# Layer norm sums in two steps through TensorE's four column groups, with a ScalarE copy between

### What does this kernel compute?

```python
def layer_norm(x, g, b):
    xf = x.astype(jnp.float32)
    mu = jnp.mean(xf, axis=-1, keepdims=True)
    var = jnp.mean(jnp.square(xf - mu), axis=-1, keepdims=True)
    return ((xf - mu) * lax.rsqrt(var + LN_EPS) * g.astype(jnp.float32) + b.astype(jnp.float32)).astype(x.dtype)
...
        x = layer_norm(ALPHA * x + gate[:, None, :] * m, p['ln_g'][i, 0], p['ln_b'][i, 0])
        shift, scale, gate = mods[:, i, 1, 0], mods[:, i, 1, 1], mods[:, i, 1, 2]
        h = modulate(x, shift, scale)
        f, fb = conv_ffn(h, ffn_buf[i], p['ffn_w_up'][i], p['ffn_conv_w'][i], p['ffn_conv_b'][i], p['ffn_w_down'][i])
        x = layer_norm(ALPHA * x + gate[:, None, :] * f, p['ln_g'][i, 1], p['ln_b'][i, 1])
```

### Which lines change?

Each sum is formed in two steps. The eight chunks are multiplied with ONES[:, 0:32] (128 x 32) into four groups of 32 output partitions of one bank, two chunks for each group, in the order 0, 2, 4, 6, 1, 3, 5, 7. ScalarE copies the bank to PS with a factor of 32, and one full product with ONES adds the four groups. The partial sums of a mean use the variance's bank and those of a variance the mean's. GpSimd's additions (`mean_sum`, `square_sum`) are gone, and its splitting of units stands without them. The new steps are placed between halves of other products (`between`), one centering is split into halves, and the order on ScalarE and VectorE is changed at some places. In the diff the semaphores' names and GpSimd's last three calls are left out.

```diff
@@ -204,8 +204,6 @@
         MB = [(0, 1, 6)] + [(3, 2, 6)] * 3
         VB = [(3, 4, 7)] + [(4, 5, 7)] * 3
         TB = (0, 1, 6, 7)
-        MADD = [(1, 1, 1)] + [(1, 1, 0)] * 3
-        VADD = [(1, 1, 0)] + [(1, 0, 0)] * 3
         V0, V1 = ROWS[:, 0, 0:NT], ROWS[:, 1, 0:NT]
         HF = XRAW
...
@@ -526,27 +524,6 @@
                         pool.wait_ge(s, v + step * a)
                         split_unit(lo + q + 12 * a, (lo + q) % 4)
 
-            def mean_sum(li, t):
-
-                c = slice(TH * t, TH * (t + 1))
-                if li:
-                    pool.wait_ge(s_dev, LD_[li] + 16 * t + 16 + 4 + 2)
-                else:
-                    pool.wait_ge(s_row, 6)
-                if li or t:
-                    pool.wait_ge(s_mean, 3 * li + t)
-                pool.tensor_tensor(PS[:, :], X[:, 0:2, c], X[:, 2:4, c], ALU.add)
-                pool.drain()
-                if li:
-                    pool.wait_ge(s_dev, LD_[li] + 16 * t + 16 + 6 + 2)
-                pool.tensor_tensor(PS[:, :], PS[:, :], X[:, 4:6, c], ALU.add).then_inc(s_msum, 1)
-
-            def square_sum(li, t):
-
-                q = SQS[li]
-                pool.wait_ge(s_sq, 2 * (3 * li + t) + 1)
-                pool.tensor_tensor(q[:, 0:2], q[:, 0:2], q[:, 2:4], ALU.add).then_inc(s_vsum, 1)
-
             def residual(li):
 
                 pool.wait_ge(s_h, 3 * li + 3)
@@ -558,18 +535,7 @@
 
             def layer_norm(li, n):
 
-                mean_sum(li, 0)
-                square_sum(li, 0)
-                if li:
-                    straight(n, n + 2)
-                    mean_sum(li, 1)
-                else:
-                    mean_sum(li, 1)
-                    straight(n, n + 1)
-                    mean_sum(li, 2)
-                    square_sum(li, 1)
-                    straight(n + 1, n + 2)
-                straight(n + 2, n + 4)
+                straight(n, n + 4)
                 residual(li)
 
 
...
@@ -833,9 +796,11 @@
             for i in range(U_GLU - 4):
                 up_unit(N_GLU + i, i % 4, UP_GLU + i)
 
-            def third(o, slot, t):
+            def third(o, slot, t, between=None):
 
                 for k in range(KC):
+                    if between and k == KC // 2:
+                        between()
                     wh = WH[:, slot, 128 * k:128 * (k + 1)]
                     wl = WL[:, slot, 128 * k:128 * (k + 1)]
                     hh, hl = HH[:, k, TH * t:TH * (t + 1)], HL[:, k, TH * t:TH * (t + 1)]
@@ -863,44 +828,45 @@
                     pe.wait_ge(s_dev, d + i + 1)
                     down_item(BK[6 + i % 2][:, 0:TH], slot, g0, i // KC, i % KC)
 
-            def mean(li, t):
-
-                b = BK[MB[li][t]][:, 0:TH]
-                ks = range(KC)
-                if MADD[li][t]:
-                    pe.wait_ge(s_msum, sum(sum(r) for r in MADD[:li]) + sum(MADD[li][:t + 1]))
-                    for i in range(2):
-                        pe.matmul(b, ONES[:, :], PS[:, i, :], start=i == 0, stop=False)
-                    ks = range(6, KC)
+            def part_count(li, t, var):
+                return 2 * (3 * li + t) + var + 1
+
+            def mean_part(li, t):
+
                 if li == 0:
                     pe.wait_ge(s_row, 8 + 2 * t)
                 elif t < 2:
                     pe.wait_ge(s_dev, LD_[li] + 16 * t + 24 + 2)
                 else:
                     pe.wait_ge(s_xr, li + 1)
-                for k in ks:
-                    m = pe.matmul(b, ONES[:, :], X[:, k, TH * t:TH * (t + 1)], start=k == 0, stop=k == KC - 1)
-                m.then_inc(s_mean, 1)
-
-            def variance(li, t):
-
-                b = BK[VB[li][t]][:, 0:TH]
-                q = SQS[li]
-                add = VADD[li][t]
-                if not add:
-                    pe.wait_ge(s_sq, 2 * (3 * li + t) + 1)
-                    for k in range(4):
-                        pe.matmul(b, ONES[:, :], q[:, k, :], start=k == 0, stop=False)
-                pe.wait_ge(s_sq, 2 * (3 * li + t) + 2)
-                for k in range(4, KC):
-                    m = pe.matmul(b, ONES[:, :], q[:, k, :], start=bool(add) and k == 4, stop=not add and k == KC - 1)
-                if add:
-                    pe.wait_ge(s_vsum, sum(sum(r) for r in VADD[:li]) + sum(VADD[li][:t + 1]))
-                    for k in range(2):
-                        m = pe.matmul(b, ONES[:, :], q[:, k, :], start=False, stop=k == 1)
-                m.then_inc(s_var, 1)
-
-            def last_glu(t, lo, hi):
+                for k in (0, 2, 4, 6, 1, 3, 5, 7):
+                    g = k // 2
+                    m = pe.matmul(BK[VB[li][t]][32 * g:32 * (g + 1), 0:TH], ONES[:, 0:32], X[:, k, TH * t:TH * (t + 1)],
+                                  start=k % 2 == 0, stop=k % 2 == 1, skip_group_check=True)
+                m.then_inc(s_part, 1)
+
+            def mean_sum(li, t):
+
+                pe.wait_ge(s_pev, part_count(li, t, 0))
+                pe.matmul(BK[MB[li][t]][:, 0:TH], ONES[:, :], PS[:, 0, :], start=True, stop=True).then_inc(s_mean, 1)
+
+            def variance_part(li, t):
+
+                pe.wait_ge(s_cent, 2 * (3 * li + t) + 2)
+                for h in range(2):
+                    pe.wait_ge(s_sq, 2 * (3 * li + t) + h + 1)
+                    for k in (4 * h, 4 * h + 2, 4 * h + 1, 4 * h + 3):
+                        g = k // 2
+                        m = pe.matmul(BK[MB[li][t]][32 * g:32 * (g + 1), 0:TH], ONES[:, 0:32], SQS[li][:, k, :],
+                                      start=k % 2 == 0, stop=k % 2 == 1, skip_group_check=True)
+                m.then_inc(s_part, 1)
+
+            def variance_sum(li, t):
+
+                pe.wait_ge(s_pev, part_count(li, t, 1))
+                pe.matmul(BK[VB[li][t]][:, 0:TH], ONES[:, :], PS[:, 1, :], start=True, stop=True).then_inc(s_var, 1)
+
+            def last_glu(t, lo, hi, between=None):
 
                 ev = 3 * (UP_GLU + 12)
                 for i in range(lo, hi):
@@ -909,23 +875,23 @@
                         pe.wait_ge(s_ev, ev - 6 + 3 * i + t + 1)
                     elif t:
                         pe.wait_ge(s_ev, ev + 4 * (t - 1) + i + 1)
-                    third(BK[(t, 3 + t, 6, 7)[i]][:, 0:TH], i, t).then_inc(s_up, 1)
+                    third(BK[(t, 3 + t, 6, 7)[i]][:, 0:TH], i, t, between).then_inc(s_up, 1)
 
             def glu_tail():
 
                 last_glu(0, 0, 4)
                 last_glu(1, 0, 1)
                 pe.wait_ge(s_ev, 3 * (UP_GLU + 12) + 4)
-                mean(0, 0)
-                last_glu(1, 1, 3)
-                variance(0, 0)
-                last_glu(1, 3, 4)
+                mean_part(0, 0)
+                last_glu(1, 1, 2, lambda: mean_sum(0, 0))
+                last_glu(1, 2, 3)
+                last_glu(1, 3, 4, lambda: variance_part(0, 0))
+                variance_sum(0, 0)
                 last_glu(2, 0, 1)
                 pe.wait_ge(s_ev, 3 * (UP_GLU + 12) + 8)
-                mean(0, 1)
-                last_glu(2, 1, 3)
-                variance(0, 1)
-                last_glu(2, 3, 4)
+                mean_part(0, 1)
+                last_glu(2, 1, 2, lambda: mean_sum(0, 1))
+                last_glu(2, 2, 4)
 
             def tail(li, up_done, a, b):
 
@@ -950,18 +916,27 @@
                 items(b, 16, 0, 0, 8)
                 items(a, 24, 2, 0, 4)
                 pe.wait_ge(s_ev, 3 * up_done)
-                mean(li, 0)
-                items(a, 24, 2, 4, 8)
+                mean_part(li, 0)
+                items(a, 24, 2, 4, 6)
+                mean_sum(li, 0)
+                items(a, 24, 2, 6, 8)
                 items(b, 32, 1, 0, 4)
-                variance(li, 0)
-                items(b, 32, 1, 4, 8)
-                items(b, 40, 2, 0, 6)
-                mean(li, 1)
-                items(b, 40, 2, 6, 8)
+                variance_part(li, 0)
+                items(b, 32, 1, 4, 6)
+                variance_sum(li, 0)
+                items(b, 32, 1, 6, 8)
+                items(b, 40, 2, 0, 2)
+                mean_part(li, 1)
+                items(b, 40, 2, 2, 4)
+                mean_sum(li, 1)
+                items(b, 40, 2, 4, 8)
                 if li == 3:
-                    variance(li, 1)
-                    mean(li, 2)
-                    variance(li, 2)
+                    variance_part(li, 1)
+                    variance_sum(li, 1)
+                    mean_part(li, 2)
+                    mean_sum(li, 2)
+                    variance_part(li, 2)
+                    variance_sum(li, 2)
 
             def first_two(li, n0, u0):
 
@@ -972,16 +947,17 @@
                         pe.wait_ge(s_xn, 2 * (3 * li + 2))
                     for q in range(2):
                         pe.wait_ge(s_unit, n0 + q + 1)
-                        third(BK[3 * q + t][:, 0:TH], (n0 + q) % 4, t).then_inc(s_up, 1)
+                        between = (lambda: variance_part(li, 1), lambda: mean_sum(li, 2))[q] if t == 0 else None
```

(68 more changed lines are left out.)

### Where does the old version spend its time?

The page is one execution under the profiler, slowest core; times in us unless marked ns, Lnnn a source line. Parts: engine busy times, 40 slices in busy tenths (PEclk is TensorE's granted clock), DMA queues, the critical chain, the costliest instruction groups (busy, mean ns, idle before and its releaser), DMA issues.

```text
span 2573.7 us, 39432 instructions
## 1 busy us (share of the span) xinstructions
PE 2444.9 (95%) x15940; PEld 2337.5 (91%) x15940; DVE 1641.2 (64%) x2224; ACT 643.2 (25%) x1255; POOL 1041.8 (40%) x526
## 2 busy tenths in 40 slices
PE   5897979998999999999999999998999999999996
PEld 2786879988999999999988999997999999999995
DVE  7785953366566666667775344657577666666675
ACT  2222531145222222222224101115322122212223
POOL 3323004455444444444434534343744344444430
PEclk8898989999999999999999999999999999999998
DMA  8687951110111111111111211110111111111102
GB/s 315 225 294 259 301 193 52 46 38 23 44 50 50 50 50 50 42 50 42 49 33 31 66 40 52 50 33 25 58 50 42 50 50 42 50 50 42 42 25 74
DMA packets 79070, 200.95 MB, mean 78 GB/s; under 512 B 27328, under 2 KB 35264, under 8 KB 77760
## 3 DMA queue, kind: packets, MB, share of 16 engines
q1 hardware_dynamic: 61952, 155.83, 17.8%
q10 hardware_dynamic: 16960, 42.80, 4.8%
HBM read 177.47 MB, written 21.14 MB: 77 GB/s over the span
## 4 chain that ended last, share of the span: by engine, by line
PE 84%; DVE 7%; ACT 3%; DMA 2%; DVEq 2%; issue 1%; ACTq 0%; POOL 0%; SPq 0%; POOLq 0%
PE bank L618 18%; PE bank L620 18%; PE bank L619 18%; PE bank L853 8%; PE bank L855 7%; PE bank L854 7%; DMA ADA<-in_wada 2%; PE bank L896 1%; PE bank L598 1%; PE bank L842 1%; PE bank L844 1%; PE bank L843 1%; ACT XRAW L1207 1%; PE bank L893 1%; DVE X L1775 1%
## 5 line engine op out<-in xcount | busy, mean ns | idle before, releaser
L618 PE MATMUL bank<-HH,WH 128*128 128x344 f32 x3024 | 974.2, 322 | 4.4 <-DVE HL L1644 3.6
L619 PE MATMUL bank<-HL,WH 128*128 128x344 f32 x3024 | 968.5, 320 | 0.0
L620 PE MATMUL bank<-HH,WL 128*128 128x344 f32 x3024 | 968.5, 320 | 0.0
L439 POOL TENSOR_TENSOR WH<-RAW,ZERO 128x1024 fp32r<-128x1024 f32 x188 | 381.5, 2029 | 1276.1 <-PE bank L620 696.1
L618 PEld LDWEIGHTS bank<-HH,WH 128*128 128x128 f32 x3024 | 570.4, 189 | 15.2 <-issue 9.0
L620 PEld LDWEIGHTS bank<-HH,WL 128*128 128x128 f32 x3024 | 570.6, 189 | 0.0
L619 PEld LDWEIGHTS bank<-HL,WH 128*128 128x128 f32 x3024 | 570.4, 189 | 0.0
L441 POOL TENSOR_TENSOR WL<-RAW,WH 128x1024 fp32r<-128x1024 f32 x188 | 532.7, 2833 | 14.7
L1723 DVE SCALAR_TENSOR_TENSOR X<-bank,MOD,X 128x344 f32<-128x344 f32 (+1 forms) x480 | 274.2, 571 | 343.2 <-PE bank L855 240.7
L853 PE MATMUL bank<-GH,WH 128*128 128x344 f32 x1248 | 407.9, 327 | 8.2 <-DVE X L1747 8.0
L855 PE MATMUL bank<-GH,WL 128*128 128x344 f32 x1248 | 400.3, 321 | 0.0
(11 more groups left out here) (309 smaller groups left out, 2286.4 us busy)
## 6 DMA issues: line engine op xcount, KB each, us to landing
RAW<-in_wstream SPq DMA_DIRECT2D x188, 512.0 KB, 3.3
ADA<-in_wada ACTq DMA_DIRECT2D x40, 1024.0 KB, 5.8
s_pack<-PKA SPq DMA_DIRECT2D x8, 1344.0 KB, 6.2
PKB<-s_pack SPq DMA_DIRECT2D x12, 512.0 KB, 5.5
PKB<-s_pack SPq DMA_DIRECT2D x8, 576.0 KB, 4.7
XRAW<-in_xT SPq DMA_DIRECT2D x8, 516.0 KB, 16.5
X<-in_xT SPq DMA_DIRECT2D x1, 4128.0 KB, 13.4
out_yT<-X SPq DMA_DIRECT2D x3, 1376.0 KB, 5.6
```

The source lines that it names most:

```text
L439: pool.tensor_tensor(WH[:, slot, :], RAW[:, slot % 2, :], bc(ZERO[:, :], [128, 1024]), ALU.add).then_inc(s_hi, 1)
L618: pe.matmul(o, wh, hh, start=k == 0, stop=False)
L619: pe.matmul(o, wh, hl, start=False, stop=False)
L620: m = pe.matmul(o, wl, hh, start=False, stop=k == KC - 1)
```

### How long did it take before?

| what | before |
|---|---|
| time, median of 3 runs (lowest to highest) | 2574.35 us (2573.57 to 2574.95) |
| the profiled execution: its own time / its span | 2575.94 us / 2573.7 us |
| mean granted TensorE clock | 0.977 |
| busy: TensorE products / VectorE / ScalarE / GpSimd | 2444.9 / 1641.2 / 643.2 / 1041.8 us |
| chain that ended last, by engine | PE 84%, DVE 7%, ACT 3%, DMA 2%, DVEq 2% |
| first norm, 545 to 606 us: TensorE products busy, clock | 48.19 of 61 us, 0.92 |
| second norm, 1347 to 1392 us: TensorE products busy, clock | 38.79 of 45 us, 0.96 |
| last norm, 2535 to 2574 us: TensorE products busy, clock | 18.47 of 39 us, 0.81 |

### What was predicted before the run?

The prediction took the serial chain at the end of the four layer norms as the bound, not TensorE's total work. Gains of 3 us for each middle norm, 4 last and 4 first made 14 us: 2560.5 us, range 2551 to 2570.

### What happened to the run time?

Slower: a run takes 0.76% more time than it did.

The changed kernel takes 2593.16 us (median; 2592.75 to 2596.46), the kernel before 2574.53 us beside it: a ratio of 1.0076, with a 95% interval of 1.0058 to 1.0093, so it is 18.6 us slower. The profiled execution took 2592.75 us, with a span of 2591.0 us.

The account below looks back on a forecast made before the run.

Parts of the forecast that it names:

- The price of the column groups: On TensorE, in each sum: first steps about 1.35 us plus a full product of about 0.58 us, 1.9 instead of 4.6 us.
- only the chain counts: At each norm's end TensorE waits for h, so some 40 us less TensorE work over 24 sums doesn't count by itself.
- the second variance leaves the path: In the two middle norms: the second third's variance no longer stands in the chain, about 3 us gained for each norm.
- The last norm: In the last of the four layer norms: 4 us gained, where the mean also comes earlier.
- The first norm: In the first of the four layer norms: 4 us gained, as its gated rows finish earlier.
- The way to the other side: ScalarE's in-order queue delays copies, TensorE stands inside split products, each norm ends 1.5 us later: 2580 us; chance of slower 0.06.

### Why was the prediction wrong?

The main cause of the slowdown is VectorE's new order in the two middle norms: the low part of the first third's h, which the next phase's first products need, is formed behind the centering of the second third. TensorE stood 5.95 us there in each of the two, and the two norms became 9.8 and 9.3 us longer. With that order put back alone the changed kernel took 2579.45 us instead of 2593.16, and with the new order put alone into the kernel before that one took 2591.69 us instead of 2574.5. It is shown from both sides. Of the 13.7 us that come back, 9.7 are the low part's place and 4.0 the splitting of the centering (2583.44 us with the low part ahead and the centering still split).

- **The price of the column groups was right.** It was said that eight fp32 products of 344 columns take about 1.35 us and the second step 0.58 us. In the trace the first steps stand at 1.30 us from start to start of the next instruction (1318.07 to 1319.37 us), where eight full ones would take 4.6 us, and the second step at 0.58 us. The Trainium skill, on its page "TensorE: Matmul & The Clock Gate", section "Why this matters for your kernels", says that products with few output columns run side by side, each on its own column group; the trace agrees for fp32.
- **That only the chain counts was right.** With the two-step sums alone (all orders and places as before), TensorE's products are busy 27.8 us less (some 40 were forecast) and the kernel 3.4 us faster (0.9978 to 0.9998 of before).
- **The step that failed: "In the middle norms the second variance leaves the path (about 3 us)", 3 us of gain for each middle norm.** They lost 9.8 and 9.3 us. The forecast had no term for VectorE's order, though the diff moves the centering ahead of the low part, and the first product of the next phase waits for the low part. Before, the low part had 1.2 us to spare: it ended at 1353.37 us and the product began at 1354.57 us. The new order alone, put into the kernel before, made it end 7.2 us later, and TensorE stood 5.96 us. Of the 7.2 us 1.5 are GpSimd's: begun behind its split of a unit, the low part took 3.08 us instead of 1.58 (3.48 us in the changed kernel). So it became what the phase waits for, and the variance, now in the middle of that product, waits with it. The term was also too large by itself: with the two-step sums alone the middle norms gained 1.6 and 0.8 us.
- **The last norm: 4 us of gain were forecast, 0.9 us were lost.** From the second third's squares to its deviation it was 6.33 us before (2537.47 to 2543.80) and is 6.25 us now (2554.72 to 2560.97); with the two-step sums alone, where the centering isn't split, it was 5.69 us (2532.97 to 2538.66). So the sums save 0.6 us there, and most of it goes back to the split. The mean came later, not earlier: from its first product to the centering the second third took 2.51 us before (2533.27 to 2535.78) and takes 4.51 us now (2548.59 to 2553.10), with two items between its steps.
- **The first norm: 4 us of gain were forecast, 6.8 us were measured.** It owes that to the moves: with the two-step sums alone that norm took 75.4 us, against 75.7 before and 68.9 with everything. The centering of the second third, moved ahead on VectorE, starts 19.2 us after that of the first instead of 25.6 us.
- **The way to the other side had the wrong engine.** TensorE standing in the product it was to do meanwhile was named, but with ScalarE's queue as the reason, and 1.5 us for each norm. TensorE waits only 3.4 us for copies in the whole changed kernel. With the copy moved behind h on ScalarE the changed kernel took 2584.35 us, but with VectorE's order put back as well 2581.72 us, no better than with that order alone: ScalarE's queue was no cause by itself.

With VectorE's old order the changed kernel is still 5 us slower than before and 8 us slower than with the two-step sums alone, though its first norm is 6.4 us shorter. The traces point to the items of the phase before (products that VectorE takes from their banks one by one) that were placed between the two steps of a sum. They put off the first third's mean by 1.56 us in each of the three later norms (4.08 us from its first product to the centering, 2.52 us before). And they use up what TensorE could do while VectorE centers and scales: it waits 18.7 us for VectorE to free banks, against 8.0 us before and 8.7 us with the two-step sums alone. This is read from the traces and not shown by a run: no run put these items back alone.

### What carries over to other kernels?

When steps of a serial stage are moved to hide a latency, follow each engine's queue and ask which later step someone else waits for now stands behind the moved one; a step with 1.2 us of slack was pushed 7.2 us back by the order alone, and it cost more than the faster sums could give. Work laid into one wait is gone from the next: two items placed between the steps of a sum left TensorE waiting 1.93 us in the centering that followed. Busy time taken from the busiest engine is worth only what stands in the chain at that place: 27.8 us less gave 3.4 us. Where the chain of waits names a releaser that ended 1.5 us before the wait did and calls the rest "issue", look for the operation that ended just before the wait did.

### What did the runs show of the hardware?

The low part of h (VectorE, both operands and result in SBUF) took 1.58 us alone and 3.48 us when it started 0.31 us behind GpSimd's split, which took 2.35 us; where it started 0.20 us ahead of the split, it took 1.58 us and the split 3.60 us. The centering, which reads a PSUM bank, took its 1.58 us beside a split all the same. The Trainium skill, on its page "SBUF — State Buffer", section "SBUF: two separate sides", says that VectorE and GpSimd share one pair of ports as an exclusive lock, and that the one that starts first holds it for its whole instruction. The trace agrees: the later one is longer by about what the first had left.
